# Forty-four products of a zeroed tile on TensorE ahead of its first item

## Chip, cores and metric

The kernel runs on the eight cores of one Trainium2 chip. The metric is the device time of the slowest core in microseconds (us). The cores share nothing while they run: each works on its own 256 positions of the sequence, and there is no exchange between them.

## What is computed

One layer of a hybrid encoder on x of 1 x 2048 x 1024 in float32:

```python
h = rms_norm(x, norm1_w)
z = h @ w_in                      # q, k, v, r, low (gated linear attention); q, k, v (window attention)
o_gla = gla_mixer(...)            # 4 heads, state carried over all earlier positions
o_swa = swa_sink_mixer(...)       # 8 query heads, window 128, rotary, sinks
x = x + concat(o_gla, o_swa) @ w_out
x = x + conv_ffn(rms_norm(x, norm2_w), w_up, conv_w, conv_b, w_down)   # 2816 wide, conv width 3
out = rms_norm(x, final_norm_w)
```

## The kernel before

Each core owns 256 positions (with 2 ahead of them for the convolution, and 128 more for the window). It also needs the state that the linear attention carries in from all earlier positions; it computes this by itself from up to 1792 earlier rows of x, in 14 tiles of 128 (the "prefix"). A float32 product with full precision is made of three products of float32r parts (`three`): every operand is split into a high part (a copy on ScalarE) and a low part (a subtraction on VectorE), and TensorE multiplies high by high, high by low, low by high. The rows with lines L531, L532 and L533 are these three.

The order of work on each engine is written out by hand in the table `ORDER`, one list for the loads, TensorE, ScalarE and VectorE. Each engine works through its list and waits on semaphores. Items named w_, cols_, rows_, Ka_, Kb_, lowT_, pre_, cum_ and KX belong to a prefix tile; the others to the core's own positions. TensorE's list begins:

- `Ka_0`: for the first prefix tile, the first half of its products with wkl (12 products of 272 columns, into a_ps). It waits for x_cols_lo (semaphore xc_lo) and for the first two wkl_lo.
- `rstd` (L594): the sum of squares of the own positions, eight float32 matmuls of 384 columns with a tile of ones, which appear as 16 rows, into bank 0 of own_ps. The first half waits for the first square (x_own_square, L966 on ScalarE), the second half for the second.
- `Kb_0`: the other 12 products of the first tile. The first six wait for the third wkl_lo (L1483 on VectorE), the last six for the fourth.
- `sk`: the first projection of the own positions (24 products of 384 columns). From there TensorE runs through the projections, the prefix tiles and the attention, then the output projection and the feed-forward part.

VectorE's list has the fourth wkl_lo (`wkl3`) behind `w_0`, the split of the first chunk of weights (L1187), which waits for ScalarE's half (L903), which waits for the load of w_raw. SyncE issues the loads of w_raw only after the first x_rows have landed (semaphore xr_load0); GpSimd issues the loads of x, the parameters and the constants in its own order. The first instruction of VectorE waits for the parameters (param_load, L1470). The product cum_0 (L569) comes some 150 products into the list.

At the end two row factors are computed on GpSimd (L525), one for each tile of 128 output rows. Two semaphores, fin_rstd0 and fin_rstd1, tell ScalarE and VectorE of them.

swa_out is a buffer of 128 x 4 x 258 floats which the window attention fills late in the first half; own_ps is a PSUM tensor of two banks of 512 floats.

Of the kernel before, what the change touches and what calls it, by code (L numbers as in the profile page):

```python
# [20 lines left out]
P = 128  # L21
# [34 lines left out]
F32, F32R, I32, U8 = mybir.dt.float32, mybir.dt.float32r, mybir.dt.int32, mybir.dt.uint8  # L56
ALU = mybir.AluOpType
# [18 lines left out]
SPLIT_AFTER = {0: "out6", 1: "out7", 2: "gate0", 4: "up0", 5: "gate1"}  # L76

ADDED = KD - 2

CONST = {}  # L80
for name, width in (("ident", P), ("later", P), ("ones", P), ("swap", P), ("invf", 1),
# [30 lines left out]
def stage(item):  # L112

    name, _, i = item.partition("_")
    return (name, int(i)) if name in STAGES else (None, None)
# [47 lines left out]
def program(nc, t_in, out):  # L163
    sems = {}

    def sem(name):
        if name not in sems:
            sems[name] = nc.alloc_semaphore(name=name)
        return sems[name]
# [3 lines left out]
    def sb(name, shape, dt=F32, at=None):  # L173

        size = int(np.prod(shape[1:])) * (1 if dt == U8 else 4)
        where = top[0] if at is None else at
        if at is None:
            top[0] += size + (-size) % 32
        tensor = nc.alloc_sbuf_tensor_at(name, list(shape), dt, offset=where)
        return tensor, where  # L180
# [27 lines left out]
    nhalf, none = sb("minus_half", [P, 1])[0], sb("minus_one", [P, 1])[0]  # L208
# [28 lines left out]
    fms, frs = sb("final_ms", [P, 4])[0], sb("final_rstd", [P, 2])[0]  # L237
# [29 lines left out]
    zsq = sb("z_sq", [P, GRP, MIX])[0]  # L267
    swaT, swaT_at = sb("swa_out", [P, GRP, MIX])
    low_z = sb("low_own_scaled", [LOW3, MIX], F32, swaT_at)[0]
    cosT, cos_at = sb("cos", [P, KEYS])  # L270
    sinT = sb("sin", [P, KEYS])[0]
    qb = sb("q_from_state", [P, 2, MIX])[0]
# [71 lines left out]
    own = nc.alloc_psum_tensor("own_ps", [P, 2, 512], F32)  # L344
# [71 lines left out]
    with nc.Block() as block:  # L416
# [28 lines left out]
        def _(pool):  # L445
# [71 lines left out]
            pool.dma_start(fnorm[:], t_in["final_norm_w"].partition_broadcast(P)).then_inc(sem("fnorm_load"), 16)  # L517
            for m in range(1, ADDED):
                pool.wait_ge(sem("x1_sq"), m + 1)
# [2 lines left out]
                pool.tensor_tensor(x1sq[:, 0, :], x1sq[:, 0, :], x1sq[:, m, :], ALU.add).then_inc(sem("x1_added"), 1)  # L522
            for t in range(2):
                pool.wait_ge(sem(f"fin_eps{t}"), 1)
                pool.tensor_tensor(frs[:, t:t + 1], fms[:, 2 * t:2 * t + 1], nhalf[:], ALU.pow).then_inc(sem(f"fin_rstd{t}"), 1)  # L525

        @block.tensor
        def _(pe):
# [210 lines left out]
            def state_step(item):  # L739

                if item in ("S0", "S1"):
                    pair = int(item[1])
                    n = V_AGAIN + 2 * pair
                    pe.wait_ge(sem("w_lo"), n + 2)
                    s0 = slot(n)
                    dst = (a_ps, r_ps)[pair][:, 0:2 * DV]
                    for k in range(KD):
                        pe.wait_ge(sem("kxT_lo"), k + 1)
                        cols, c = slice(pair * P, (pair + 1) * P), slice(k * P, (k + 1) * P)
                        last = three(dst, (kxT_hi[:, k, cols], kxT_lo[:, k, cols]),  # L750
                                     (w_all[:, s0:s0 + 2, 1, c], w_all[:, s0:s0 + 2, 0, c]), k == 0, k == KD - 1)
                    last.then_inc(sem("S"), 1)
                elif item in ("intra0", "intra1"):

                    pe.wait_ge(*all_freed("act"))
                    pe.wait_ge(*all_freed("dve"))
                    for h in (2 * int(item[5]), 2 * int(item[5]) + 1):
                        pair, par = h // 2, h % 2
                        o = head_bank(h)
                        if h >= 2:  # L760

                            pe.wait_ge(sem("kxT_lo"), KD)
                        pe.matmul(o, vA[:, h, :], PA[:, par, pair, :], start=True, stop=False)
                        pe.matmul(o[:, P:MIX], vB[:, h, :], PB[:, par, pair, :], start=False, stop=False)
                        pe.matmul(o[:, OWN:MIX], vC[:, h, :], PC[:, par, pair, :], start=False, stop=False)

            for item in ORDER["pe"]:
                name, i = stage(item)
                if name:
                    prefix(name, i)  # L770
                elif item in steps:
                    own_step(item)
                elif item in STATE:
                    state_step(item)
# [24 lines left out]
            def sum_squares(m):  # L799

                pe.wait_ge(sem("x1_sq"), m + 1)
                if m == 0:
                    pe.wait_ge(sem("x1_added"), ADDED - 1)
                return pe.matmul(own[:, 0, 0:MIX], ones, x1sq[:, m, :], start=(m == 0), stop=(m == KD - 1))
# [34 lines left out]
            def raise_(c, half):  # L839
# [12 lines left out]
                for k in range(KD):  # L852
                    if (c, half, k) == (0, 0, KD // 2):
                        for m in range(ADDED, KD):
                            last = sum_squares(m)
# [31 lines left out]
        def _(act):  # L887
# [270 lines left out]
                               ).then_inc(sem("fin_sq"), 1)  # L1158

            act.wait_ge(sem("y_norm"), 3)  # L1160
            act.wait_ge(sem("fin_rstd0"), 1)
            act.activation(fin[0][:, 0:512], fin[0][:, 0:512], ACT.Copy, scale=frs[:, 0:1]).then_inc(sem("fin0"), 1)
            act.wait_ge(sem("fin_rstd1"), 1)
            act.activation(fin[1][:, 0:384], fin[1][:, 0:384], ACT.Copy, scale=frs[:, 1:2]
                           ).then_inc(sem("fin_first"), 1)
            act.wait_ge(sem("fin_first"), 1)
# [3 lines left out]
        def _(dve):  # L1170
# [66 lines left out]
            def own_step(item):  # L1237
# [219 lines left out]
                elif item.startswith("norm"):  # L1457
# [5 lines left out]
                    for g in range(KVH):  # L1463
                        dve.tensor_tensor(prob[0:nq, g], prob[0:nq, g],
                                          rden[0:nq, g].unsqueeze(2).to_broadcast([nq, GRP, WK]), ALU.mult
                                          ).then_inc(sem("swa_prob"), 1)

            dve.wait_ge(sem("param_load"), 16)

            dve.tensor_scalar(nsinks[:], sinks, -1.0, None, ALU.mult)  # L1470
# [139 lines left out]
            def y_norm(b):  # L1610

                dve.wait_ge(sem("fin_sq"), b + 1)
                c = slice(b % 2 * 512, (b % 2 + 1) * 512)
                dve.tensor_tensor(fin[b // 2][:, c], kx_ps[:, b, :], fnorm[:, c], ALU.mult).then_inc(sem("y_norm"), 1)
# [11 lines left out]
            y_norm(2)  # L1626
            add_eps(1)
            y_norm(3)
            dve.wait_ge(sem("fin_rstd1"), 1)
            dve.wait_ge(sem("y_norm"), 4)  # L1630
            dve.tensor_scalar(fin[1][:, 384:], fin[1][:, 384:], frs[:, 1:2], None, ALU.mult).then_inc(sem("fin1"), 1)
            dve.wait_ge(sem("fin_rstd0"), 1)
            dve.tensor_scalar(fin[0][:, 512:], fin[0][:, 512:], frs[:, 0:1], None, ALU.mult).then_inc(sem("fin0"), 1)


# [80 lines left out]
def _build(nc):  # L1716
    shapes = {"stream": (len(CHUNKS), P, D), "wkl": (P, KD * KL), "w_low": (P, KD * LOW3), "w2": (LOW3, QK),
              "params": (P, PARAM_W), "consts": (P, CONST_W), "x_cols": (NT, P, D), "x_rows": (NT, P, D),
              "x_own": (P, KD * KEYS), "final_norm_w": (D,), "masks": (P, NL * P)}
    t_in = {n: nc.dram_tensor("in_" + n, s, F32, kind="ExternalInput").ap() for n, s in shapes.items()}  # L1720
    t_in["pos"] = nc.dram_tensor("in_pos", (KEYS,), I32, kind="ExternalInput").ap()
    out = nc.dram_tensor("out_dram", (OWN, D), F32, kind="ExternalOutput").ap()
    program(nc, t_in, out)
# [37 lines left out]
```

## Time and profile before

| | before |
|---|---|
| median of 3 runs | 468.52 us (467.27 to 468.71) |
| the profiled execution | 468.26 us |
| span of its slowest core (core 3) | 466.5 us |
| spans of the eight cores | 463.1 to 466.5 us |
| mean granted clock of the cores | 0.982 to 0.993 |
| busy on core 3: TensorE, VectorE, ScalarE, GpSimd | 434.3, 337.3, 273.7, 61.7 us |
| HBM read | 69.86 MB |

The span runs from the first to the last instruction of a core; the profiled execution's time also has what lies around it. Busy time of TensorE says only that matmuls were in flight. The granted clock is a share of full speed, 1.00 being 2.4 GHz and 0.50 being 1.2 GHz. Starts are in us from the start of the span of the core that a row is of. Where matmuls run back to back, the distance between the starts of neighbours is what one costs; the duration in a row is longer, as they overlap.

### The profile page before, as it was taken

The page shows a single profiled execution, that of the slowest core. Times are in us where ns is not written, and L with a number is a line of the kernel's source. Part 1 is how long each engine was busy: PE and PEld are TensorE (multiplying, and loading weights), DVE is VectorE, ACT ScalarE, POOL GpSimd, SP SyncE. Part 2 cuts the span into 40 slices and gives each one's busy share as a digit, 9 for nine tenths or more (in the row PEclk, how much of TensorE's full clock was granted, in tenths as well). Part 3 has the DMA queues.
Part 4 walks back from the last instruction along what each step waited for, and adds up shares of the span by engine and source line. Part 5 has one row for each costly group of instructions (what it writes and reads, how often), then busy time and mean ns, then how long its engine had stood idle before and what let it go on. Part 6 is the DMA issues. An engine that isn't in the chain of part 4 may idle for free.

```text
span 466.5 us, 8141 instructions; the slowest of 8 cores (463.1 to 466.5 us)
## 1 busy us (share of the span) xinstructions
PE 434.3 (93%) x3146; PEld 400.7 (86%) x3146; DVE 337.3 (72%) x607; ACT 273.7 (59%) x485; POOL 61.7 (13%) x107
## 2 busy tenths in 40 slices
PE   0569999999999999999999999999999999999993
PEld 0359999999999988977988999999999999999992
DVE  0877666686747497983875968978778788788764
ACT  2767373556866457965373766655555556556533
POOL 6100232322322231132000400000000000000000
PEclk9979999999999997999999999999999999999998
DMA  8972344444443451211495946666666555555102
GB/s 211 272 248 92 107 165 136 136 136 159 128 168 113 158 181 44 93 48 45 105 260 176 267 145 183 188 190 184 190 185 183 182 182 183 179 186 185 41 0 90
DMA packets 19846, 71.44 MB, mean 153 GB/s; under 512 B 2259, under 2 KB 2403, under 8 KB 19808
## 3 DMA queue, kind: packets, MB, share of 16 engines
q1 hardware_dynamic: 14688, 52.30, 36.6%
q0 software_dynamic: 4976, 18.42, 12.7%
q8 instruction: 25, 0.41, 0.4%
q10 hardware_dynamic: 144, 0.20, 0.1%
q14 instruction: 13, 0.11, 0.1%
HBM read 69.86 MB, written 1.05 MB: 152 GB/s over the span
## 4 chain that ended last, share of the span: by engine, by line
PE 77%; DMA 9%; issue 5%; DVE 4%; ACT 3%; POOL 2%; DVEq 0%; ACTq 0%; POOLq 0%
PE own_ps L531 8%; PE own_ps L532 8%; PE own_ps L533 8%; PE kx_ps L531 8%; PE kx_ps L533 7%; PE kx_ps L532 7%; DMA x_rows_raw<-in_x_rows 6%; PE r_ps L531 4%; PE r_ps L533 4%; PE r_ps L532 4%; PE a_ps L531 4%; PE a_ps L532 3%; PE a_ps L533 3%; DMA w_raw<-in_stream 3%; ACT x_rows_hi L920 1%
## 5 line engine op out<-in xcount | busy, mean ns | idle before, releaser
L1187 DVE TENSOR_TENSOR w_split<-w_raw,w_split 128x1024 fp32r<-128x1024 f32 x96 | 116.6, 1217 | 10.3 <-ACT w_split L903 10.2
L903 ACT ACTIVATE w_split<-w_raw 128x1024 fp32r<-128x1024 f32 x96 | 100.3, 1047 | 8.6 <-DMA w_raw<-in_stream 8.6
L531 PE MATMUL own_ps<-h_hi,w_split 128*128 128x258 f32 (+1 forms) x320 | 93.4, 292 | 0.0
L532 PE MATMUL own_ps<-h_lo,w_split 128*128 128x258 f32 (+1 forms) x320 | 92.1, 288 | 0.0
L533 PE MATMUL own_ps<-h_hi,w_split 128*128 128x258 f32 (+1 forms) x320 | 91.9, 287 | 0.0
L531 PEld LDWEIGHTS own_ps<-h_hi,w_split 128*128 128x128 f32 x320 | 61.2, 191 | 1.2 <-DVEq L1318 0.3
L532 PEld LDWEIGHTS own_ps<-h_lo,w_split 128*128 128x128 f32 x320 | 61.1, 191 | 0.7
L533 PEld LDWEIGHTS own_ps<-h_hi,w_split 128*128 128x128 f32 x320 | 60.9, 190 | 0.0
L531 PE MATMUL kx_ps<-kd_hi,x_rows_hi 128*128 128x256 f32 x112 | 35.3, 315 | 1.9 <-DVE kd_lo L1234 1.9
L531 PE MATMUL a_ps<-wkl_hi,x_cols_hi 128*128 128x272 f32 x56 | 18.4, 328 | 19.8 <-DVE x_cols_lo L1203 16.3
L1132 ACT ACTIVATE conv_gate<-gate_scaled,params 128x256 f32<-128x256 f32 x22 | 13.2, 602 | 37.4 <-DVE gate_scaled L1566 37.4
L531 PE MATMUL kx_ps<-w_split,gated_hi 128*128 128x512 f32 x88 | 34.7, 395 | 0.5 <-DVE gated_lo L1599 0.5
L532 PE MATMUL kx_ps<-w_split,gated_hi 128*128 128x512 f32 x88 | 34.8, 395 | 0.0
L533 PE MATMUL kx_ps<-w_split,gated_lo 128*128 128x512 f32 x88 | 34.8, 395 | 0.0
L533 PE MATMUL kx_ps<-kd_hi,x_rows_lo 128*128 128x256 f32 x112 | 32.3, 288 | 0.0
L532 PE MATMUL kx_ps<-kd_lo,x_rows_hi 128*128 128x256 f32 x112 | 32.2, 288 | 0.0
L1136 ACT ACTIVATE conv_up<-up_scaled,params 128x256 f32<-128x256 f32 x22 | 13.3, 602 | 28.8 <-DVE up_scaled L1566 28.8
L531 PEld LDWEIGHTS a_ps<-wkl_hi,x_cols_hi 128*128 128x128 f32 x56 | 11.3, 202 | 20.4 <-DVE x_cols_lo L1203 16.3
L525 POOL TENSOR_TENSOR final_rstd<-final_ms,minus_half 128x1 f32<-128x1 f32 x2 | 1.1, 552 | 194.8 <-DVE final_ms L1618 194.8
L531 PEld LDWEIGHTS kx_ps<-kd_hi,x_rows_hi 128*128 128x128 f32 x112 | 21.8, 194 | 4.2 <-DVE kd_lo L1234 2.8
L1207 DVE TENSOR_TENSOR x_rows_lo<-x_rows_raw,x_rows_hi 128x1024 fp32r<-128x1024 f32 x14 | 17.0, 1217 | 11.5 <-ACT x_rows_hi L923 11.5
L531 PE MATMUL a_ps<-h_hi,w_split 128*128 128x258 f32 x88 | 25.3, 288 | 0.0
(377 smaller groups left out, 1175.1 us busy)
## 6 DMA issues: line engine op xcount, KB each, us to landing
w_raw<-in_stream SPq DMA_DIRECT2D x96, 512.0 KB, 4.6
x_cols_raw<-in_x_cols POOLq DMA_DIRECT2D x14, 512.0 KB, 4.8
x_rows_raw<-in_x_rows POOLq DMA_DIRECT2D x14, 512.0 KB, 4.1
x_own<-in_x_own POOLq DMA_DIRECT2D x2, 768.0 KB, 14.6
wkl_raw<-in_wkl SPq DMA_DIRECT2D x4, 272.0 KB, 6.9
masks_in<-in_masks POOLq DMA_DIRECT2D x1, 512.0 KB, 17.8
final_norm<-in_final_norm_w POOLq DMA_DIRECT2D x1, 512.0 KB, 4.3
out_dram<-fin SPq DMA_DIRECT2D x1, 512.0 KB, 3.9
```

Source lines behind the costliest of these rows:

```text
L525: pool.tensor_tensor(frs[:, t:t + 1], fms[:, 2 * t:2 * t + 1], nhalf[:], ALU.pow).then_inc(sem(f"fin_rstd{t}"), 1)
L531: pe.matmul(dst, lhs[0], rhs[0], start=first, stop=False, skip_group_check=check)
L532: pe.matmul(dst, lhs[0], rhs[1], start=False, stop=False, skip_group_check=check)
L533: return pe.matmul(dst, lhs[1], rhs[0], start=False, stop=last, skip_group_check=check)
L903: act.activation(w_parts[slot(n)][0], w_raws[slot(n)][:], ACT.Copy).then_inc(sem("w_hi"), 1)
L920: act.activation(xr[u][1][:], xr[u][0][:], ACT.Square, scale=D ** -0.5, accum_out=ms[:, u:u + 1]).then_inc(sem("x_ms"), 1)
L1132: act.activation(cg[u][:], zg[u][:, 2:MIX], ACT.Identity, scale=cw[:, 2, c:c + 1], bias=cb[:, c:c + 1]).then_inc(sem("gate_tap"), 1)
L1136: act.activation(cu[u][:], zu[u][:, 2:MIX], ACT.Identity, scale=cw[:, 2, NF + c:NF + c + 1], bias=cb[:, NF + c:NF + c + 1]).then_inc(sem(" ...
L1187: dve.tensor_tensor(lo, w_raws[slot(n)][:], hi.bitcast(F32), ALU.subtract).then_inc(sem("w_lo"), 1)
L1207: dve.tensor_tensor(xr[u][2][:], xr[u][0][:], xr[u][1][:].bitcast(F32), ALU.subtract).then_inc(sem("xr_lo"), 1)
```

## The change

VectorE gets a memset of zeros into a new tile `warm` of 128 x 512 as its first instruction; the tile lies in the space of swa_out. TensorE waits for it and then makes 44 products of 512 columns of that tile with itself, each with start and stop set, into bank 0 of own_ps, ahead of Ka_0. Nothing reads them. Since a semaphore is needed, fin_rstd0 and fin_rstd1 become one semaphore fin_rstd that GpSimd raises twice; the waits for the first become waits for 1, those for the second waits for 2.

```diff
+WARM = 44
@@
     low_z = sb("low_own_scaled", [LOW3, MIX], F32, swaT_at)[0]
+    warm = sb("warm", [P, 512], F32R, swaT_at)[0]
@@
-                pool.tensor_tensor(frs[:, t:t + 1], fms[:, 2 * t:2 * t + 1], nhalf[:], ALU.pow).then_inc(sem(f"fin_rstd{t}"), 1)
+                pool.tensor_tensor(frs[:, t:t + 1], fms[:, 2 * t:2 * t + 1], nhalf[:], ALU.pow).then_inc(sem("fin_rstd"), 1)
@@
+            pe.wait_ge(sem("warm"), 1)
+            for n in range(WARM):
+                pe.matmul(own[:, 0, :], warm[:, 0:P], warm[:], start=True, stop=True)
             for item in ORDER["pe"]:
@@
-            act.wait_ge(sem("fin_rstd0"), 1)
+            act.wait_ge(sem("fin_rstd"), 1)
             act.activation(fin[0][:, 0:512], fin[0][:, 0:512], ACT.Copy, scale=frs[:, 0:1]).then_inc(sem("fin0"), 1)
-            act.wait_ge(sem("fin_rstd1"), 1)
+            act.wait_ge(sem("fin_rstd"), 2)
@@
+            dve.memset(warm[:].bitcast(F32), 0.0).then_inc(sem("warm"), 1)
             dve.wait_ge(sem("param_load"), 16)
@@
-            dve.wait_ge(sem("fin_rstd1"), 1)
+            dve.wait_ge(sem("fin_rstd"), 2)
@@
-            dve.wait_ge(sem("fin_rstd0"), 1)
+            dve.wait_ge(sem("fin_rstd"), 1)
```

## Rows read from the trace of the kernel before

**Rows 1.** Page, part 4: the chain that ended last, shares by engine

```profile
PE 77%; DMA 9%; issue 5%; DVE 4%; ACT 3%; POOL 2%; DVEq 0%; ACTq 0%; POOLq 0%
```

**Rows 2.** Cores: span and mean granted clock of three of the eight

```profile
core 0: 463.3 us, clock 0.988
...
core 2: 466.3 us, clock 0.985
core 3: 466.5 us, clock 0.982
```

**Rows 3.** Timeline, core 3, TensorE: start, us, instruction, [idle before, what ended it]

```profile
16.32 0.60 PE L531 MATMUL a_ps<-wkl_hi,x_cols_hi 128*128 128x272 f32 x1 [16.32 <-DVE x_cols_lo L1203]
16.71 0.43 PE L532 MATMUL a_ps<-wkl_lo,x_cols_hi 128*128 128x272 f32 x1
...
19.21 3.04 PE L594 MATMUL own_ps<-x_own_square,consts 128*128 128x384 f32 x8
...
19.83 2.42 PE L594 MATMUL own_ps<-x_own_square,consts 128*128 128x384 f32 x7
...
23.68 2.85 PE L594 MATMUL own_ps<-x_own_square,consts 128*128 128x384 f32 x8 [1.43 <-ACT x_own_square L966]
...
30.82 0.60 PE L531 MATMUL a_ps<-wkl_hi,x_cols_hi 128*128 128x272 f32 x1 [3.52 <-DVE wkl_lo L1483]
```

**Rows 4.** The chain in order of time, core 3: start, us, what

```profile
4.07 15.35 DMA x_rows_raw<-in_x_rows
19.44 8.35 DMA w_raw<-in_stream
...
30.13 0.65 DVE wkl_lo L1483
```

**Rows 5.** Windows, core 3: stretch, busy of five engines, PEclk, DMA, GB/s

```profile
30.80:36.80 6.00, 5.98 (x20) 5.98 (x21) 5.00 (x16) 5.91 (x9) 0.00 (x0) 0.50 0.19 79
```

**Rows 6.** Timeline, core 3, first 12 us, ScalarE and VectorE

```profile
0.74 1.28 ACT L1083 ACT_TABLE_LOAD   x1 [0.74 <-PEq L1757]
...
10.98 0.17 DVE L1470 TENSOR_SCALAR minus_sinks<-params 128x8 f32<-128x8 f32 x1 [10.98 <-DMA params<-in_params]
```

**Rows 7.** Timeline, core 3, TensorE: neighbouring products of 512 columns

```profile
332.71 0.39 PE L531 MATMUL kx_ps<-w_split,gated_hi 128*128 128x512 f32 x1
332.94 0.40 PE L532 MATMUL kx_ps<-w_split,gated_hi 128*128 128x512 f32 x1
```

**Rows 8.** Line L569: ns min/median/max, first and last start; core 3, then core 2

```profile
L569 PE MATMUL a_ps<-g_rows,consts x14: 378/379/483, 52.8 to 211.8; 128*128 128x256 f32 x14
...
L569 PE MATMUL a_ps<-g_rows,consts x14: 378/379/483, 49.0 to 211.6; 128*128 128x256 f32 x14
```

**Rows 9.** Timelines, core 2: TensorE, then ScalarE and VectorE

```profile
17.70 0.60 PE L531 MATMUL a_ps<-wkl_hi,x_cols_hi 128*128 128x272 f32 x1 [17.70 <-DVE x_cols_lo L1203]
...
26.38 0.58 PE L531 MATMUL a_ps<-wkl_hi,x_cols_hi 128*128 128x272 f32 x1
...
29.11 0.39 PE L531 MATMUL a_ps<-wkl_hi,x_cols_hi 128*128 128x272 f32 x1 [1.52 <-DVE wkl_lo L1483]
...
21.37 1.47 ACT L966 ACTIVATE x_own_square<-x_own 128x1536 f32<-128x1536 f32 x1
...
25.16 0.72 DVE L1483 TENSOR_TENSOR wkl_lo<-wkl_raw,wkl_hi 128x544 fp32r<-128x544 f32 x1
```

**Rows 10.** Windows, core 2, behind the same wait

```profile
29.10:36.80 7.70, 7.69 (x45) 7.56 (x46) 5.18 (x17) 7.61 (x12) 0.00 (x0) 1.00 0.28 96
```

**Rows 11.** Core 7: TensorE's wait (us, times, longest), and the windows around it

```profile
PE a_ps L531 <- DVE wkl_lo L1483: 2.1, 1, 2.1
...
26.00:32.50 6.50, 4.39 (x20) 4.03 (x19) 4.95 (x8) 6.26 (x9) 0.00 (x0) 0.74 0.54 204
```

**Rows 12.** Windows of a later stretch: core 3, then core 0

```profile
174.00:184.00 10.00, 9.33 (x72) 8.40 (x70) 7.53 (x21) 7.14 (x12) 1.52 (x4) 0.66 0.06 23
...
174.00:184.00 10.00, 9.03 (x76) 7.75 (x76) 9.83 (x25) 9.13 (x16) 1.88 (x3) 1.00 0.29 79
```

## The prediction

> **What bounds the kernel now.** I read the chain of work that ended last, then the spans and clocks of the cores, then the first 40 us in order of time. The chain's shares are 77% TensorE [rows 1]: nearly all of the span is one uninterrupted stream of matmuls, and anything that delays this stream shows in the end time. The time counted is that of the slowest core, here core 3 with 466.5 us, but core 2 stands at 466.3, and core 0 at 463.3 [rows 2]. The profiled execution took 468.26 us, so 1.8 us lie outside the span; it is 0.26 us under the median of 468.52. The three times lie between 467.27 and 468.71, that is 0.3% apart, and 0.3% (1.4 us) is also about what a measurement of this kernel can tell from no change.
>
> The change works on the start only, so I ask what sets the start. On core 3 TensorE waits 16.3 us for x_cols_lo, runs the 12 products of Ka_0, then rstd, whose second half waits until 23.68 for the second square of x_own, then the first six products of Kb_0, and stands 3.5 us for wkl_lo until 30.82 [rows 3]. From 30.82 on it hardly waits. What ends that last wait is seen in the chain of this stretch: x_rows from HBM until 19.42, the first chunk of w_raw from 19.44 for 8.35 us, the split of it on ScalarE and VectorE, and the last wkl_lo behind it at 30.13 [rows 4]. No TensorE instruction stands in it ahead of 30.82. TensorE's work before that is done in the shadow of two loads.
>
> The clock has to be read with care here. The granted clock reads 1.00 from the start, but from the second product of Ka_0 at 16.71 to the first of rstd at 19.21 lie eleven distances of 0.227 us [rows 3], and 272 columns in 0.227 us are 1.2 GHz. So the first stretch ran at the lower level whatever the column says. On rstd the distance falls from 0.62 us (19.21 to 19.83) to 0.35 (seven in 2.42 us) [rows 3], so the higher level came 3.5 us after the first product. Part 1 of the Trainium skill's page TensorE: Matmul & The Clock Gate warns that clock events of a trace are not always reliable (the subsection "Seeing it yourself"); the spacing above is this case's instance. After the wait that ends at 30.82 the granted clock is 0.50 until 36.8 [rows 5]: this second slow stretch lies in the stream that sets the end, and it is the only place where an earlier warm-up could pay.
>
> **The change part by part.** The memset of warm on VectorE is a 128x512 write; no such instruction is in the trace. The nearest rows bound it: 0.17 us for 128x8 [rows 6] and 0.72 us for 128x544 with two operands [rows 9], so 0.2 to 0.7 us. VectorE has nothing until 10.98 [rows 6], so this is covered ten times over. If the cover failed, by holding up GpSimd's issue of the loads that stand in the same microseconds, all loads would come at most these 0.7 us later; by default I take 0. Below nothing it can't be. Behind the memset in VectorE's queue is the wait for the parameters, which ends at 10.98 anyway.
>
> TensorE's wait for warm holds back only Ka_0, which can't start before 16.32. The engines are at work from 0.74 us (ScalarE's table load) [rows 6], so the first product starts at about 1.0 to 1.7 us. A product has 512 columns. At the higher level such products follow each other in 0.233 us (332.71, 332.94) [rows 7]; at the lower one, 512 columns at the 1.2 GHz worked out above take 0.427 us. That is 44 x 0.233 = 10.3 us and 44 x 0.427 = 18.8 us for the two ends. As the clock rose 3.5 us after the first product on core 3 before, I take 3.5 us at the lower level (8 products) and 36 x 0.233 = 8.4 us after it: 11.9 us, so the last ends at about 13 to 13.6, and at up to 1 or 2 us later on a core where the clock rises later. That leaves 2 to 3 us until 16.32. The weight loads of the products run beside them, as they do in all rows of the stream. Cost on the path: 0.
>
> What it gives: if the clock stays up until Ka_0, 12 products save 12 x (0.227 - 0.113) = about 1.4 us (0.113 being 272 columns at 2.4 GHz) and the first rstd product 0.3. That is 1.7 us of earlier work ahead of a wait for ScalarE's square, which ended at 23.68 on core 3, and of a 3.5 us wait that the load sets [rows 3, 4]. What is late next is then the same load as before. Gain on the path: 0 on this count.
>
> What it gives at 30.82: first a price. From the end of this wait to the first cum product (L569) it takes 52.8 - 30.82 = 22.0 us on core 3 [rows 3, 8], and on core 2, which waited 1.52 us only and ran on at clock 1.00, 49.0 - 29.11 = 19.9 us [rows 8 to 10]. So the slow stretch costs 2.1 us where it is full. But the idle time that precedes it isn't touched: it begins after Kb_0's sixth product, and this can't come much earlier, since rstd's second half waits for a square and Kb_0 for the third wkl_lo. The idle of 3.5 us stays or grows. Core 2 with 1.5 us kept its clock, core 7 with 2.1 (a mean clock of 0.74 from 26.0 to 32.5 [rows 11]) and core 3 with 3.5 lost it. Also, 2 to 3 us idle now stand between the last added product and Ka_0 on core 3, and on core 2, whose Ka_0 starts at 17.70 [rows 9], more than 3: by the same rows the warmth is probably lost before the first item. So I take 0.
>
> Here the same page speaks on both sides. Its Part 1 says that the low clock is the default and that activity lifts it; by that the added products do what they are meant to do. Its subsection "HAM oscillation" says that an idle stretch brings the clock down again. The trace agrees with the second by the clock of 0.50 after the 3.5 us wait. By the first alone the sum would be 2.1 us lower on core 3, by the second it is unchanged.
>
> The two semaphores fin_rstd0 and fin_rstd1 become one that counts to 2. GpSimd raises it in program order, first for t=0, so "1" means what fin_rstd0 meant and "2" what fin_rstd1 meant; no wait ends at another time. Cost 0, both ways.
>
> The sum: 468.26 + 0 (memset) + 0 (44 products) + 0 (first items) + 0 (second slow stretch) + 0 (semaphores) = 468.3 us.
>
> **The rivals.**
>
> (a) The clock is carried through. If it stays up across both waits, core 3 saves 2.1 us and ends at 464.4. For it: the slow stretches at 30.8 come from a state that earlier activity may shift. Against it: the wait there is 3.5 us. And the slowest core is then core 2 with 466.3, which lost nothing at this place, so that this execution would give 0.2 us only, 468.1. Only where core 2's late slow stretches don't coincide does the whole 2.1 us come out: 466.2. That the warm-up makes the start of a kernel faster is also what the page's table "Why this matters for your kernels" would lead one to expect (to warm up with matmuls first); here by 0.2 to 2.1 us.
>
> (b) Slower: an earlier start lengthens the idle. On core 2 rstd ran without a break, its second square being done at 21.37 + 1.47 = 22.84, and Kb_0 began at 26.38, although the third wkl_lo was there at 25.16 + 0.72 = 25.88 [rows 9]. With Ka_0 and the first half of rstd at the higher level TensorE is early for both: the second half starts at 22.84, its eight products end 8 x 0.35 = 2.8 us later at 25.6, and Kb_0 starts at 25.9, 0.5 us sooner. The idle grows from 1.52 to 2.0 us, and from 2.1 on (core 7) the clock fell. Core 2 then pays 2.1 us, ends at 468.4, and the time is 468.26 + 1.9 = 470.2. It decides from an idle of some 2 us on core 2 or another core near the slowest.
>
> (c) The products don't lift the clock and run low throughout: 18.8 us from 1.2 us on, to 20.0. Ka_0 then starts 3.7 us late and ends at 20.0 + 12 x 0.227 = 22.7. If the clock stayed low, rstd would take 16 x 0.62 = 9.9 us to 32.6 and Kb_0's first six 1.4 to 34.0, which is 3.2 us past 30.82: 471.5. If it rises during rstd the wait at 30.82 takes all of it and the cost is nothing. Zeros are the only thing that speaks for it.
>
> (d) The slow stretches later in the kernel fall otherwise. At 174 to 184 us core 3 had a mean clock of 0.66 and core 0 of 1.00 [rows 12], and core 0 ended 3.2 us sooner in the list of cores. Such stretches move with nothing in this change, and they spread the times by the 1.4 us that the three show.
>
> **How the numbers follow.** No effect (with (d) as its spread) 0.66; (a) 0.17; (b) 0.13; (c) 0.04. Of (a) about half gives over 0.3% (0.08), of (b) most (0.10), of (c) half (0.02); the spread of the first adds 0.06 faster and 0.05 slower. So faster 0.14, slower 0.17, same 0.69. The forecast is 468.3. The low end is (a) in full, 466.2, drawn in to 466.4 since it is the end of a case of 0.17; the high end is (b), 470.2. The likeliest case alone spans 467.2 to 469.4.
>
> **What would show it.** Right: 44 rows of 128x512 into own_ps from about 1 us, in two spacings near 0.43 and 0.23, ending by 15; Ka_0 at 16 to 18 as before; the wait for the last wkl_lo ending at 29 to 32 as before; the clock still falling in it on most cores. Wrong for the first-item step: Ka_0 at 0.13 us spacing on all cores and a first cum product earlier than 49.0. Rival (b) would show as idle over 2 us and clock 0.5 behind it on all eight cores. The prediction would be wrong altogether if the products delayed x_cols_lo or the first w_raw chunk.

## The result and the profile after

The changed kernel took 471.07 us in the median of its 8 runs, and the kernel before 468.13 us in the 8 runs beside it: a ratio of 1.0055, 95% interval 1.0036 to 1.0074. Forecast were 468.3 us and no change that can be measured. The change costs about half a per cent. Every median is over all runs, while a ratio leaves out the runs in which the cores of one die ran at a lower clock or the time was over 1.5% above the kernel's fastest, so a ratio can differ a little from the quotient of the medians.

First the cores of the profiled execution (470.59 us), to be held against [rows 2]; those left out lie between 463.3 and 467.5 us.

```profile
core 3: 463.8 us, clock 0.982
core 4: 468.7 us, clock 0.979
```

The slowest core is now core 4, with the lowest mean clock of the eight. Its timeline at the start (start, us, instruction, [idle before, what ended it]) answers to [rows 3]:

```profile
0.91 0.48 DVE L1474 MEMSET warm<- 128x512 f32 x1 [0.91 <-PEq L1764]
...
1.45 11.87 PE L772 MATMUL own_ps<-warm 128*128 128x512 f32 x44 [1.45 <-DVE warm L1474]
16.78 0.39 PE L534 MATMUL a_ps<-wkl_hi,x_cols_hi 128*128 128x272 f32 x1 [3.47 <-DVE x_cols_lo L1209]
17.02 0.29 PE L535 MATMUL a_ps<-wkl_lo,x_cols_hi 128*128 128x272 f32 x1
17.14 0.29 PE L536 MATMUL a_ps<-wkl_hi,x_cols_lo 128*128 128x272 f32 x1
...
31.65 0.39 PE L534 MATMUL a_ps<-wkl_hi,x_cols_hi 128*128 128x272 f32 x1 [2.17 <-DVE wkl_lo L1490]
```

The memset takes 0.48 us, the 44 products end at 13.3 (at 13.1 to 14.6 on the eight cores), Ka_0 starts at 16.78 and the wait for the last wkl_lo ends at 31.65. So the start went as forecast in what it costs. The line of the first and last cumulative product on core 4 (old line 569, now 572; the columns are those of [rows 8]):

```profile
L572 PE MATMUL a_ps<-g_rows,consts x14: 378/379/483, 52.4 to 211.7; 128*128 128x256 f32 x14
L572 PE MATMUL r_ps<-g_rows,consts x14: 377/379/483, 63.1 to 224.4; 128*128 128x256 f32 x14
```

The first cum product starts at 49.2 to 52.5 on the eight cores, where it was 49.0 to 52.8. The loss lies 160 us later: between the last a_ps and the last r_ps product core 4 needs 224.4 - 211.7 = 12.7 us. The same two rows of the kernel before, core 3:

```profile
L569 PE MATMUL r_ps<-g_rows,consts x14: 377/379/483, 63.7 to 222.0; 128*128 128x256 f32 x14
```

With 211.8 from [rows 8] that is 10.2 us. I call this time the last cum distance; read on all cores it is 10.2 to 10.3 us eight times before (10.3 with finer figures, so the two are one value). After, it is 12.8, 10.3, 10.5, 10.3, 12.7, 12.8, 13.2 and 10.3 us on cores 0 to 7. Core 4 after against core 3 before, the slowest of each: to the first cum product -0.4 us, from there to the last a_ps 159.3 against 159.0, last cum distance +2.5, rest 244.3 against 244.5. The sum is the 2.2 us between 466.5 and 468.7.

What fills the 2.5 us is seen in the windows 216 to 224 us (busy of TensorE, PEclk, DMA, GB/s), first of cores 3 and 4 after:

```profile
core 3: us, PE busy (x), PEclk, DMA share, GB/s
216.00:224.00 8.00, 8.00 (x79) 1.00 0.00 0
...
core 4: us, PE busy (x), PEclk, DMA share, GB/s
216.00:224.00 8.00, 6.51 (x54) 0.79 0.00 0
```

The granted clock falls to its lower level (1.2 GHz) in this window on the four cores with the long distance, and on none before. What TensorE did ahead of the fall is in core 4's timeline:

```profile
208.51 0.62 POOL L460 DMA_DIRECT2D x_rows_raw<-in_x_rows  x1 [6.16 <-PE kx_ps L536]
...
213.83 1.06 ACT L926 ACTIVATE x_rows_hi<-x_rows_raw 128x1024 fp32r<-128x1024 f32 x1 [0.82 <-DMA x_rows_raw<-in_x_rows]
...
216.59 0.29 PE L564 MATMUL r_ps<-consts,low_aug 128*50 128x128 f32 x1 [0.57 <-DVE low_aug L1217]
...
217.80 0.39 PE L534 MATMUL kx_ps<-kd_hi,x_rows_hi 128*128 128x256 f32 x1 [0.92 <-DVE kd_lo L1240]
```

and of core 3 before:

```profile
208.58 0.62 POOL L457 DMA_DIRECT2D x_rows_raw<-in_x_rows  x1 [5.80 <-PE kx_ps L533]
...
212.97 1.05 ACT L920 ACTIVATE x_rows_hi<-x_rows_raw 128x1024 fp32r<-128x1024 f32 x1
...
216.02 0.29 PE L561 MATMUL r_ps<-consts,low_aug 128*50 128x128 f32 x1
...
216.94 0.39 PE L531 MATMUL kx_ps<-kd_hi,x_rows_hi 128*128 128x256 f32 x1 [0.62 <-DVE kd_lo L1234]
```

GpSimd issues the last load of x_rows at the same time in both. Before, ScalarE finds the data there; after, it waits 0.82 us. TensorE then stands twice, 0.57 and 0.92 us, where it stood once for 0.62, and the clock falls at 219.9. The chain of work in order of time says the same: on core 4 it now runs through this transfer, and on core 3 before it passes from TensorE to ScalarE at this place with no transfer in it.

```profile
208.51 5.29 DMA x_rows_raw<-in_x_rows
213.83 1.16 ACT x_rows_hi L926 x2
```

Why is the transfer late? Its data are the same. The DMA view of core 4 from 205 to 215 us (queues, then issues with their landing in us) shows who else is there:

```profile
q0 software_dynamic: 144, 0.52, 16.3%
q8 instruction: 1, 0.02, 0.6%
...
x_rows_raw<-in_x_rows POOLq DMA_DIRECT2D x1, 512.0 KB, 5.3
```

and of core 3 before, 206 to 216 us:

```profile
q0 software_dynamic: 144, 0.52, 18.1%
...
x_rows_raw<-in_x_rows POOLq DMA_DIRECT2D x1, 512.0 KB, 4.0
```

One packet of queue 8, which loads instructions, came into the transfer. It takes 0.6% of the time of the 16 DMA engines in 10 us, that is 0.96 us on one engine, and the load lands 1.3 us later. Before, this packet comes at 219.4 on core 3, when nothing else moves (DMA view, 214 to 220 us):

```profile
q8 instruction: 1, 0.02, 1.0%
```

The pages count such packets over the whole run: after,

```profile
span 468.7 us, 8230 instructions; the slowest of 8 cores (463.3 to 468.7 us)
...
PE 446.6 (95%) x3190; PEld 409.7 (87%) x3190; DVE 338.7 (72%) x608; ACT 273.9 (58%) x485; POOL 62.8 (13%) x107
...
q8 instruction: 26, 0.43, 0.4%
```

and before:

```profile
span 466.5 us, 8141 instructions; the slowest of 8 cores (463.1 to 466.5 us)
...
PE 434.3 (93%) x3146; PEld 400.7 (86%) x3146; DVE 337.3 (72%) x607; ACT 273.7 (59%) x485; POOL 61.7 (13%) x107
...
q8 instruction: 25, 0.41, 0.4%
```

The program has 89 instructions more: the memset, and for each of the 44 products a matmul and a weight load (3146 to 3190 in both columns). TensorE's 6292 counted instructions come in 25 packets of 0.41/25 MB = 16 KB, so a packet holds some 252 or a few more. I took 256 as an estimate. The Trainium skill's page Trainium Architecture — The Big Picture, section "The software stack", says that an instruction has 64 bytes, by which 16 KB are 256; it puts the copying of the programs at load time, while here the packets come during the run, and the trace decides. With 88 more instructions at the front, every later packet boundary should be reached 88 instructions earlier in the stream. In the trace the packet that stood 9.3 to 10.8 us behind the issue of the last x_rows load on the eight cores before stands 1.0 to 4.1 us behind it after, while that load is still in flight.

That was the theory for the experiments: **the products do no harm by their work. Their instructions shift the loads of TensorE's own program onto a data load which TensorE is about to need.** The rivals: the products' activity makes the clock fall later, or the fall at 216 to 224 us is chance.

### The profile page after: what moved, and what is told of

The parts are those of the page before. It is cut to its first block, busy times and chain, and to the rows that moved or that the text cites. A ratio compares the mean times of both kernels' runs of the same rounds, so it can differ in the third digit from the quotient of the medians.

```text
span 468.7 us, 8230 instructions; the slowest of 8 cores (463.3 to 468.7 us)
## 1 busy us (share of the span) xinstructions
PE 446.6 (95%) x3190; PEld 409.7 (87%) x3190; DVE 338.7 (72%) x608; ACT 273.9 (58%) x485; POOL 62.8 (13%) x107
## 3 DMA queue, kind: packets, MB, share of 16 engines
q0 software_dynamic: 4976, 18.42, 12.8%
## 4 chain that ended last, share of the span: by engine, by line
PE 78%; DMA 9%; issue 5%; DVE 3%; ACT 2%; POOL 2%; DVEq 0%; ACTq 0%; POOLq 0%
PE own_ps L534 8%; PE own_ps L535 8%; PE own_ps L536 8%; PE kx_ps L534 8%; PE kx_ps L535 7%; PE kx_ps L536 7%; DMA x_rows_raw<-in_x_rows 6%; PE r_ps L534 4%; PE r_ps L536 4%; PE r_ps L535 4%; PE a_ps L534 4%; PE a_ps L535 4%; PE a_ps L536 4%; DMA w_raw<-in_stream 3%; PE own_ps L680 2%
## 5 line engine op out<-in xcount | busy, mean ns | idle before, releaser
L1138 ACT ACTIVATE conv_gate<-gate_scaled,params 128x256 f32<-128x256 f32 x22 | 13.2, 602 | 37.4 <-DVE gate_scaled L1573 37.4
L1142 ACT ACTIVATE conv_up<-up_scaled,params 128x256 f32<-128x256 f32 x22 | 13.2, 602 | 28.8 <-DVE up_scaled L1573 28.8
L534 PE MATMUL a_ps<-h_hi,w_split 128*128 128x258 f32 x88 | 25.3, 288 | 0.0
L535 PE MATMUL a_ps<-h_lo,w_split 128*128 128x258 f32 x88 | 25.0, 284 | 0.0
L536 PE MATMUL a_ps<-h_hi,w_split 128*128 128x258 f32 x88 | 24.9, 283 | 0.0
L536 PE MATMUL r_ps<-h_hi,w_split 128*128 128x258 f32 x88 | 24.9, 283 | 0.0
```

What stands on the lines that cost most here:

```text
L534: pe.matmul(dst, lhs[0], rhs[0], start=first, stop=False, skip_group_check=check)
L535: pe.matmul(dst, lhs[0], rhs[1], start=False, stop=False, skip_group_check=check)
L536: return pe.matmul(dst, lhs[1], rhs[0], start=False, stop=last, skip_group_check=check)
L1138: act.activation(cg[u][:], zg[u][:, 2:MIX], ACT.Identity, scale=cw[:, 2, c:c + 1], bias=cb[:, c:c + 1]).then_inc(sem("gate_tap"), 1)
L1142: act.activation(cu[u][:], zu[u][:, 2:MIX], ACT.Identity, scale=cw[:, 2, NF + c:NF + c + 1], bias=cb[:, NF + c:NF + c + 1]).then_inc(sem(" ...
```

## The experiments

The first three kernels ran on a chip on which the kernel before itself took 494.7 us in the median, so I read their traces and not their times. Three terms recur: the last cum distance, the program load (queue 8) within the flight of the last x_rows load, and the landing, from issue to the end of the last packet of that load (3.2 to 3.8 us before).

**Memset and semaphores without the products.** The wait of TensorE for the memset goes too.

```diff
-WARM = 44
+WARM = 0
-            pe.wait_ge(sem("warm"), 1)
```

> The changed kernel with no added products: the memset and the one semaphore for both row factors stay, TensorE's wait for the memset goes. Two theories for the 2.6 us that the change costs. Code theory: the 88 instructions of the 44 products (a weight load and a matmul each) move every later load of TensorE's program code to an earlier point of the stream; one of these loads, seen at 216 to 219 us before, now falls at 206 to 212 us into the load of the last x_rows, which then lands about 1 us late, TensorE waits for it and its clock falls. Clock theory: the warm-up itself, by its activity, brings falls of the clock at other places. Both expect the time of the kernel before here, 467.5 to 468.7, with code loads near 217 us again. Only if the memset or the semaphore costs something is it slower.

The program load is where it was before, and the last cum distance is 10.2 to 10.3 us on all eight cores. So the memset and the merged semaphores are not the cause of the long distance.

**44 products of 64 columns.** The same number of instructions, an eighth of the columns.

```diff
-                pe.matmul(own[:, 0, :], warm[:, 0:P], warm[:], start=True, stop=True)
+                pe.matmul(own[:, 0, 0:64], warm[:, 0:P], warm[:, 0:64], start=True, stop=True)
```

> The changed kernel with 44 products of 64 columns in place of 512: the same 88 instructions, an eighth of the columns. They end by about 6 us (44 x 0.107 us), so nothing is warm at 16 us. Code theory: as slow as the change, 470.5 to 471.5, with a code load at 206 to 212 us, a last x_rows load of over 5 us on several cores, and granted clocks under 1 at 216 to 224 us. Clock theory: the time of before, 468.1, give or take 0.5.

> The 44 products of 64 columns once more (88 added instructions, hardly any work). Code theory: as slow as the change beside it within 0.7 us, code loads at 204 to 212 us, a last cum distance of 12 us or more on some cores. Clock theory: the time of before.

In the first run the program load stands 1.3 to 3.7 us behind the issue on all cores; four of them land at 4.3 to 5.0 us and have a distance of 12.3 to 13.2, the other four land at 3.2 to 3.3 and have 10.3. On the second chip the same kernel took 469.98 us against 468.19, ratio 1.0037 (1.0017 to 1.0056), though none of the eight cores of its one profiled execution, which took 468.66 us, had the long distance. A profile shows one draw and the median many. An eighth of the columns costs more than half of what the change costs on the same chip (1.0065, below). The products themselves surprised me (core 4, groups by line):

```profile
L772 PE MATMUL own_ps<-warm 128*128 128x64 f32 x44 | 9.6, 402 | 1.4 <-DVE warm L1474 1.4
```

That is 9.6/44 = 0.218 us each, near the 0.233 us of a product of 512 columns at the higher level [rows 7].

**128 products of 128 columns.** 256 further instructions, one packet by the estimate, so that the boundaries should fall where they did before.

```diff
-WARM = 44
+WARM = 128
-                pe.matmul(own[:, 0, :], warm[:, 0:P], warm[:], start=True, stop=True)
+                pe.matmul(own[:, 0, 0:P], warm[:, 0:P], warm[:, 0:P], start=True, stop=True)
```

> The changed kernel with 128 products of 128 columns in place of 44 of 512: 256 instructions, so that later code loads should fall where they fell before if one load of 16 KB holds 256 instructions of 64 bytes (an estimate from 25 such loads for 3146 weight loads and as many matmuls). TensorE is busy for 128 x 0.06 to 0.11 us, 8 to 13 us, so the warm-up stays. Code theory: 467.5 to 468.8, code load back at 215 to 220 us, last x_rows load near 4 us. Clock theory: as slow as the change, 470 to 471.5.

The program load is back at 9.3 to 10.7 us behind the issue, with 10.2 to 10.3 us on all eight cores. The timeline of core 4:

```profile
1.45 27.57 PE L772 MATMUL own_ps<-warm 128*128 128x128 f32 x128 [1.45 <-DVE warm L1474]
28.82 0.54 PE L534 MATMUL a_ps<-wkl_hi,x_cols_hi 128*128 128x272 f32 x1
29.15 0.43 PE L535 MATMUL a_ps<-wkl_lo,x_cols_hi 128*128 128x272 f32 x1
29.38 0.43 PE L536 MATMUL a_ps<-wkl_hi,x_cols_lo 128*128 128x272 f32 x1
```

Ka_0 follows the products without a gap at a spacing of 0.23 us, the lower level. So behind 27.6 us of narrow products the clock still stood at its lower level, and they cost 12 us of start besides.

**Empty instructions.** 88 of them in the kernel before, 168 behind the products of the change.

```diff
+            for n in range(88):
+                pe.nop(nofuse=True)
```

> The kernel before with 88 empty instructions in TensorE's stream ahead of its first item, and nothing else: no memset, no product. Code theory: the loads of code fall as with the change (206 to 212 us), so it is 2 to 3 us slower than before, 470 to 471.5, on some cores the last x_rows load takes over 4.3 us, and the distance between the last cum products (L569 or its counterpart, a_ps to r_ps) is 12 us or more there instead of 10.2. Clock theory: equal to before within 0.5 us.

> The changed kernel with 168 empty instructions behind its 44 products, so that the stream is 256 instructions longer than before and code loads fall where they fell before, with the whole warm-up kept. Code theory: back to before, 467.3 to 468.7, last cum distance 10.2 us on all cores. Clock theory: as slow as the change, 470 to 471.5.

Both failed as experiments: their pages count 8141 and 8230 instructions, as many as before and after, so that no empty instruction was in the program. They stand as repeats of the two kernels: 473.07 us against 472.80 (ratio 0.9981, 0.9942 to 1.0019) with the long distance on no core, and 472.81 (1.0009, 0.9975 to 1.0044) with 12.2 us on one.

**22 products.**

> The change with 22 products of 512 columns: half the instructions, the warm-up ends by about 8 us. Code theory: code loads 2 to 3 us later than with the change, at 209 to 215 us, mostly behind the last x_rows load (which lands at 209 to 212): 468.0 to 469.5, collisions on few cores. Clock theory: half of the cost, 469.5.

On seven cores the program load stands 9.3 to 10.4 us behind the issue, as before, and on core 7 it stands 5.1 behind it. So 44 further instructions hardly move it, where 88 move it by 5 to 10 us: its place goes with the count of instructions, but not evenly, and why is open. It stays clear of the x_rows load: landing 3.2 to 3.4 us and distance 10.2 to 10.3 on all eight, ratio 0.9998 (0.9966 to 1.0029).

**The change again, twice.**

> The changed kernel once more, on the same chip as the three beside it: 2 to 3 us slower than before by both theories; last cum distance of 12 us or more on some cores.

> The changed kernel, on the same chip as the two beside it: 2 to 3 us slower than before, a last cum distance of 12 us or more on some cores.

Ratios 1.0030 (0.9999 to 1.0061) and 1.0065 (1.0037 to 1.0093). The long distance is on cores 0, 2 and 4 in the first and on 3 and 5 in the second. It changes cores from execution to execution.

**11 products in float32.** They are issued as 22 pairs, so 44 instructions more as with 22 products, with 11.6 us of TensorE's time, nearly that of the change.

```diff
-WARM = 44
+WARM = 11
-                pe.matmul(own[:, 0, :], warm[:, 0:P], warm[:], start=True, stop=True)
+                pe.matmul(own[:, 0, :], warm[:, 0:P].bitcast(F32), warm[:].bitcast(F32), start=True, stop=True)
```

> The changed kernel with 11 float32 products of 512 columns in place of 44 float32r ones. A float32 product takes four passes and stands in the trace as two weight loads and two matmuls (the eight of rstd appear as 16 rows), so TensorE streams the same 44 x 512 columns with 44 added instructions instead of 88. Code theory: the code loads come at 213 to 218 us, behind the last x_rows load, no core has a last cum distance over 10.4 us, and the time is that of the kernel before within 0.7 us although the whole warm-up is kept. Clock theory: as slow as the change, 2 to 3 us over before.

The last x_rows load stays clear (distance 10.3 on all eight), yet the ratio is 1.0042 (1.0023 to 1.0062), where the theory left 0.7 us at most. In its trace the 600th to the 800th product behind the added ones take 26.4 to 30.8 us on the eight cores, where before seven take 25.3 to 26.5 and one 28.5. A program load falls at 115 to 119 us there (121 to 125 before), beside loads of w_raw. That this is the cause is argued, not shown: 22 products have the same shift, take 25.6 to 28.6 us there, and showed no loss on their chip. So I can't say from this pair what the activity alone costs.

**88 semaphore increments, no product, no memset.** The kernel before with the longer program alone.

```diff
+            for n in range(88):
+                pe.sem_inc(sem("pad"), 1)
```

> The kernel before with 88 semaphore increments in TensorE's stream ahead of its first item: as many instructions as the change adds, no product, no memset, no effect on the array. (The empty instructions of e4 and e5 left the code loads where they were, so those two didn't test this.) Code theory: code loads in the last third of the prefix at 204 to 212 us as with the change, mean span of the cores up by about 1 us, time 1.003 to 1.0065 of before. Clock theory: the time of before, 0.998 to 1.002.

> The kernel before with 88 semaphore increments on TensorE, no product and no memset: its program is as long as the changed kernel's. Theory (the length of the program alone makes the change's loss): the same time as the changed kernel beside it within 0.3%, ratio to the kernel before 1.003 to 1.006. Rival (the 11.9 us of products add a part of their own): 1.000 to 1.003, and the changed kernel beside it over 0.2% slower than this one.

Ratios 1.0030 (1.0000 to 1.0060) and 1.0032 (1.0007 to 1.0057) on two chips. The first interval just touches no change. The first item is not delayed (16.70 us on core 1 of the second run). The long distance is on core 1 in the first run, whose profiled execution took 466.55 us in spite of it, and on cores 1, 3 and 7 in the second (470.31 us). Core 1 of the second run, its wait in the timeline, its windows from 215 to 223 us, and its chain:

```profile
213.69 1.06 ACT L922 ACTIVATE x_rows_hi<-x_rows_raw 128x1024 fp32r<-128x1024 f32 x1 [0.96 <-DMA x_rows_raw<-in_x_rows]
217.66 0.39 PE L531 MATMUL kx_ps<-kd_hi,x_rows_hi 128*128 128x256 f32 x1 [0.92 <-DVE kd_lo L1236]
```

```profile
215.00:223.00 8.00, 6.38 (x44) 0.79 0.00 0
```

```profile
208.23 5.43 DMA x_rows_raw<-in_x_rows
```

The same picture as on core 4 of the change, without one product ahead of the first item. This answers the main question: the longer program alone makes the wait and the fall of the clock, and it alone comes with a loss of 0.3%.

**The change and 168 increments.** 88 + 168 = 256 instructions more than before, the products included.

```diff
             for n in range(WARM):
                 pe.matmul(own[:, 0, :], warm[:, 0:P], warm[:], start=True, stop=True)
+            for n in range(168):
+                pe.sem_inc(sem("pad"), 1)
```

> The changed kernel with 168 semaphore increments behind its 44 products: the stream is 256 instructions longer than before, so each code load should fall at the same row as before, with the whole warm-up kept. Code theory: 0.998 to 1.002 of before, code load about 10 us behind the issue of the last x_rows, no last cum distance over 10.4 us. Clock theory: as slow as the change, 1.0055.

480.88 us, ratio 1.0284 (1.0255 to 1.0312). The group of the first items tells why:

```profile
L534 PE MATMUL a_ps<-wkl_hi,x_cols_hi 128*128 128x272 f32 x56 | 17.9, 319 | 21.8 <-issue 21.8
```

168 increments took 21.8 us, 0.13 us each, and Ka_0 starts at 36.3. As a way to mend the change it is useless. For the place of the program load it is clean: all 44 products ran, the load is back at 9.2 to 11.3 us behind the issue, and no core has the long distance. Whether the loss is gone with it can't be read here. From the 150th product (the added ones not counted) to the end the cores need 414.8 us in the mean, where it was 415.3 before and 416.6 after the change, but the 88 increments on the same chip need 414.8 too, and four more profiled executions with 88 further instructions (the increments again, the 64 columns again, the change a third and a fourth time) lie between 414.4 and 415.3. So the eight cores of one execution don't tell such differences apart.

**A late x_rows load without the longer program.** GpSimd makes 8 increments ahead of the last issue.

```diff
+                if i == NT - 1:
+                    for n in range(8):
+                        pool.sem_inc(sem("pad"), 1)
```

> The kernel before, with nothing ahead of TensorE's first item; GpSimd makes 8 semaphore increments just ahead of issuing the last load of x_rows (an estimate of about 1 us from the 0.13 us of one on TensorE in the run with 168), so that the 512 KB land about 1 us later on every core, while TensorE has the program of before. Theory (a landing 1 us late at this place is enough: TensorE waits, its clock falls, and the core ends 2 to 3 us later): the distance of the last cumulative sum from its a_ps to its r_ps is 12 or more on most cores where it was 10.2 to 10.3, the granted clock falls in 216 to 224 us, the loads of TensorE's program stay some 10 us behind the issue, and the time is 470 to 471. Rival (the late landing costs no more than its own 1 us, and the fall of the clock comes of the products' heat): 468.5 to 469.2, distance up to 11.3, clock 1.00 there.

467.86 against 467.58 us, ratio 1.0006 (0.9991 to 1.0022): both theories were wrong in part. The issue came 0.9 us later (2.3 us ahead of the last a_ps product on core 3, 3.2 before), and seven cores had a distance of 10.4 to 10.6, so 0.1 to 0.3 us more and no fall of the clock. On core 4 the load happened to take longer (3.9 us) and landed 1.6 us behind the last a_ps product. There the fall came, 12.5 us:

```profile
core 4: us, PE busy (x), PEclk, DMA share, GB/s
215.00:223.00 8.00, 8.00 (x65) 0.79 0.01 2
```

So a late landing is enough, with no program load beside it, but only one that is late enough. I therefore sorted all 136 cores of the 17 profiled executions of this case (before, after and the fifteen experiments) by how long behind the start of the last a_ps product the last packet of x_rows landed:

```
landed behind a_ps     cores   last cum distance, us   of them 12 or more
up to 0.8 us             100   10.2 to 10.3              0
0.8 to 1.14 us            14   10.3 to 10.7              0
1.15 us or more           22   10.9 to 13.4             21
```

The clock fell within 12 us behind the start of that a_ps product on exactly the 21 cores with the long distance, 7.8 to 9.0 us behind it, and on no other.

And by the program load: in 72 cores (nine executions, all with 88 further instructions) it came while the x_rows load was in flight, on 19 of them only within 0.02 us of its end. 27 of the 72 landed more than 4.0 us behind the issue, and 20 had the long distance. In the other 64 cores none landed later than 4.0, and only the one just told had it.

**The change a fourth time,** beside the last two.

> The changed kernel beside the two others. Theory (length of the program): ratio 1.004 to 1.007, within 0.2% of the kernel with 88 increments; in its profile one to four cores have a distance of 12 or more in the last cumulative sum, each with a load of TensorE's program within 5 us behind the issue of the last x_rows, and none without one. Rival (products add their own part): over 0.2% above the kernel with 88 increments, and cores with the long distance but without a program load beside the x_rows.

469.24 against 467.58 us, ratio 1.0030 (1.0009 to 1.0050), a little under the expected 1.004, and 88 increments beside it 468.84 and 1.0032. The long distance is on cores 0 and 2, both with a program load 1.2 to 1.3 us behind the issue. The DMA view of core 2, 204 to 214 us:

```profile
q8 instruction: 1, 0.02, 1.2%
...
x_rows_raw<-in_x_rows POOLq DMA_DIRECT2D x1, 512.0 KB, 5.3
```

No part of the loss is left for the products on this chip, within the 0.2% or so of the intervals.

How much of the loss is made at this one place is an estimate. The 20 long distances are 2.5 us longer than 10.3 in the mean, which over 72 cores is 0.7 us a core. On this chip the mean span of a core, over all runs that the ratios count, was 463.4 us before, 464.0 with the 88 increments and 464.1 with the change, so 0.6 and 0.8 us more. The two agree. But in only four of the nine profiled executions with 88 further instructions was the slowest core one with the long distance; in the others a core that lost its time elsewhere ended last. Other program loads moved as well, and what they did at their new places was not measured.

## Why the prediction was wrong

**The terms of the start held.** The memset took 0.48 us, between the forecast 0.2 and 0.7, and started its products at 1.45. 44 products took 11.87 us on core 4, where 11.9 were worked out, and ended at 13.3 there and by 14.6 on all cores. Ka_0 was not delayed. The merged semaphores cost nothing: the kernel with them and no product has the distances of before. One reading was loose and changed nothing: the 0.35 us taken for a product of rstd at the higher level holds the overhang of the last one, and neighbours stand 0.32 us apart (20.15, 20.47 on core 3).

**The first items went partly otherwise.** I took the warmth to be lost before Ka_0. On core 4 it was not: after 3.47 us idle Ka_0 ran at 0.12 us spacing (17.02, 17.14). So it was on cores 1, 2, 5 and 7 for at least nine of the twelve products, and only on core 6 did Ka_0 start at 0.23 us. On cores 0 and 3 it lasted for the first products only; core 3:

```profile
17.02 0.29 PE L535 MATMUL a_ps<-wkl_lo,x_cols_hi 128*128 128x272 f32 x1
17.15 0.38 PE L536 MATMUL a_ps<-wkl_hi,x_cols_lo 128*128 128x272 f32 x1
17.32 0.43 PE L534 MATMUL a_ps<-wkl_hi,x_cols_hi 128*128 128x272 f32 x1
17.55 0.43 PE L535 MATMUL a_ps<-wkl_lo,x_cols_hi 128*128 128x272 f32 x1
```

The term on the path was 0 as forecast, since the waits for the square and for wkl_lo swallow it: the latest first cum product moved from 52.8 to 52.5.

**The second slow stretch stayed on most cores,** as forecast: behind the last wkl_lo the mean clock from 31 to 37 us was 0.72 to 0.73 on cores 1 to 4 and 0.89 on core 7. Rival (a) did not hold for the slowest cores: core 4 waited 2.17 us only and its clock fell none the less, and core 2, at 1.00 before, lost it. But on cores 0 and 6, at 0.59 and 0.72 before, the clock now stayed at 1.00 through waits of 2.61 and 2.46 us. So in part rival (a) came true, on cores that don't set the time, and the length of the wait alone doesn't tell which core keeps its clock. The table "Why this matters for your kernels" of the Trainium skill's page TensorE: Matmul & The Clock Gate says to warm up with matmuls ahead of what is measured. The trace agrees as far as Ka_0 on core 4, 0.12 us apart instead of 0.23, and what is won there ends in a wait for a load.

**Rival (b) was not what happened.** On core 2 the idle ahead of wkl_lo did grow, from 1.52 to 3.66 us, and its first cum product came at 52.5 instead of 49.0; but wkl_lo itself was 2.8 us later there, and the slowest start of the eight did not get later. The loss is not at this place. Rival (c) fell with the 11.87 us.

**The step that failed** is the sentence in rival (d), that the late slow stretches "move with nothing in this change", and with it the sum, which had a term for each instruction's time but none for its place in the program. I read the part of the page on the DMA queues for bytes only. The row of queue 8 was there: 25 packets that arrive during the run, at places that go with the count of TensorE's instructions. 88 instructions on top of 6292 moved one of them by 5 to 10 us, into a load with little slack. The price of a hit was 1.9 to 3.2 us on a core (12.2 to 13.4 us where 10.3 stood), the chance about 20 in 72 cores, and the time counts the worst of eight. Five comparisons of the change, the one with the lost empty instructions among them, came to ratios of 1.0009 to 1.0065, that is 0.4 to 3.0 us.

The slack was to be seen as well. The prediction says that from 30.82 us on TensorE hardly waits, but the chain of the kernel before has four more loads behind that time, on core 3:

```profile
75.18 4.24 DMA x_rows_raw<-in_x_rows
84.88 4.06 DMA x_rows_raw<-in_x_rows
117.28 4.24 DMA w_raw<-in_stream
194.79 4.06 DMA x_rows_raw<-in_x_rows
```

A chain with loads in it is no uninterrupted stream of matmuls: whatever makes such a load late can make the end late.

What one engine's packet does to a whole load agrees with the Trainium skill's page DMA: Bandwidth & Descriptors, section "Why a DMA increments its semaphore by 16 and not by 1": the 16 engines finish a load independently, and it counts as landed when the last has. The trace's packet of 0.96 us and the landing 1.3 us later fit it. That both were on the same engine is argued from this; the views name no engine.

No version that ran beat the kernel before.

What stays open: whether the products' activity costs up to 0.3% of its own, which the first and third comparisons would allow (1.0055, and 1.0065 beside 1.0037 for the 44 products of 64 columns) and the fourth doesn't ask for; what the other moved program loads cost; why 44 further instructions left this one in place; and what the 11 float32 products paid for.

## What to carry to other kernels

Instructions added ahead of a long unrolled stream can also shift where the program's own loads fall in it, here some 200 us later. When a change that should be free costs a fraction of a per cent, compare the places of the instruction queue's packets with the loads that land just in time, and test with as many harmless instructions as the change adds, and with one whole packet of them. And warming TensorE up ahead of work that waits for HBM gave nothing here: look first whether a load or the engine ends the wait.

## What the runs showed of the hardware

A fall of the clock multiplied a small wait: landings up to 0.8 us behind a_ps cost nothing, 0.8 to 1.14 us cost at most 0.5, and from 1.15 on 21 of 22 cores paid 1.9 us or more. On core 4 the clock fell behind two waits of 0.57 and 0.92 us. Products of 64 and 128 columns with a weight load each took 0.218 and 0.215 us, and 27.6 us of the latter left the clock at 1.2 GHz, while 44 of 512 columns were done in 11.6 to 13.1 us on the eight cores, where 18.8 was worked out for the lower level. A semaphore increment on TensorE took 0.13 us when 168 stood in a row.
